# Twenty of 48 weight groups with the activations stationary and 512 weight columns moving, and a token-major residual and norm

## The chip, the cores and the metric

The kernel runs on one core of one Trainium2 chip. The metric is the device time of one execution in microseconds. TensorE (PE, with its weight loads as PEld), VectorE (DVE), ScalarE (ACT) and GpSimd (POOL) each run their own instruction stream; SyncE (SP) issues most DMAs. They are tied together by semaphores only.

## What is computed

One decoder layer on 256 tokens, with 16 meta tokens ahead of them (L = 272), D = 2048, in float32:

```
h  = LN0(concat(meta, x))
proj = h @ w_in        -> cb, cc, cx, q, k, v, o, gates, ga, gb
y_a = cb * conv3(cc * cx);   y_b = sigmoid(o) * rmsnorm(mLSTM(q, k, v)) * mh_norm_w
mix = (sigmoid(ga) * (y_a @ p_a) + sigmoid(gb) * (y_b @ p_b)) @ w_o
h  = LN1(ALPHA * h + mix)
h  = LN2(ALPHA * h + PEER(h))      out = h[:, 16:]
```

PEER scores 8 heads of keys with h @ peer_wq, takes the top 16 experts per head, and gathers 128 rows of peer_u and of peer_v for each token.

## The kernel before

Every weight matrix is cut into groups of 512 columns (GW); there are 48 groups, numbered G, in the order q/k/v heads (0 to 7), conv (8 to 19), ga and p_a in turn (20 to 27), o (28 to 31), gb and p_b in turn (32 to 39), w_o (40 to 43), peer_wq (44 to 47). A group has 2048 rows, in 8 halves of two 128-row tiles. SP loads raw in four chunks of 1 MB (L273). For each half ACT rounds raw to hi in fp32r (split_hi, L623), and DVE forms lo = raw - hi (split_lo, L892), into a ring of four halves (SLOT_N); both walk up to AHEAD = 3 halves into the next group before they do a group's closing work, in program order. The activations are split likewise: xh/xl, yh/yl, mh/ml, hh1/hl1, each feature-major (128 features by tokens, 16 tiles).

PE's group (L342) walks the halves. For each of four blocks nb of 128 weight columns the weights are stationary and the tokens move, 256 or so columns:

```python
mm(o, wh, rh[:, kt, c0:c1], kt == 0, False)
mm(o, wh, rl[:, kt, c0:c1], False, False)
last = mm(o, wl, rh[:, kt, c0:c1], False, kt == KT - 1)
```

That is 8 x 4 x 2 x 3 = 192 matmuls a group, four PSUM banks (0 to 3), and a feature-major result. Each group starts a bank as soon as its last user has read it (blocks_evacuated); the last matmul of blocks 0 to 2 counts block_done, each half counts halves_used.

ACT evacuates ga, o and gb with a sigmoid into sig (L651); DVE multiplies (L1068 for p_a, L1093 for p_b), adds merged, and splits the sum with ACT into mh and ml. w_o's groups add the residual ALPHA*(xh + xl) on DVE into h1pre, feature-major (L1108, L1114).

LN1 then needs tokens on partitions. PE transposes h1pre in 32 blocks (L522), DVE takes bn_stats from PSUM (L924), POOL raises to the power -0.5 (L1312), ACT normalises to xn1 (token-major), PE transposes xn1 back in 32 blocks (L529), ACT applies ln1_g and ln1_b in 32 activations into h32, DVE makes hh1 and hl1 in 1024-column pieces (L1127, L1128). Meanwhile POOL loads g1_bc and b1_bc (issued at L1342) and makes the token-major h1 in four instructions of 2048 columns (L1349, L1350). peer_wq's first group waits for h1t_ready, one piece of four tiles for each two halves. In the peer_wq stage DVE has splits, top-k and the first dot products in one queue. After it come the gathers of PEER: POOL issues the row DMAs, DVE forms dot products from u rows (L1190), ACT makes diagonals, and PE adds v rows with fp32 matmuls of 512 columns.

## Time and profile before

| | |
|---|---|
| three runs | 2584.28, 2585.98, 2592.0 us; median 2585.98 |
| the profiled execution | span 2580.5 us from its first to its last instruction; no time of it beyond the span is printed |
| mean granted TensorE clock | 0.956 |
| PE, PEld busy | 2159.8 us (84%), 1550.6 us (60%) |
| DVE, ACT, POOL busy | 1379.9, 678.6, 651.4 us |
| DMA | 748.91 MB, mean 290 GB/s |

Busy is time in which an engine has an instruction under way; matmuls overlap, so their busy share says little of the pace, and the distance between their starts is read instead. The chain of waits follows the work that ended last back to the start. The first 1262 us are projections and mixing, the rest is PEER's gathers.

### The profile page before, as it was taken

What the parts mean: (1) busy time and instruction counts of PE and PEld (TensorE: products, weight loads), DVE (VectorE), ACT (ScalarE), POOL (GpSimd) and SP (SyncE); (2) the same over time, 40 slices, a digit from 0 to 9 for tenths busy, and PEclk for the clock granted to TensorE, in tenths of its full rate; (3) what the DMA queues carried; (4) which work ended last, traced back from release to release, by engine and by line L of the source; (5) the groups of instructions that cost most, each with busy time, mean ns of one, the idle gap of its engine ahead of it and who ended that gap; (6) DMA issues with size and microseconds to landing.
All of it is one profiled execution on the core that took longest, in us unless ns stands there. A gap on an engine that the chain in (4) does not pass through costs nothing.

```text
span 2580.5 us, 32787 instructions
## 1 busy us (share of the span) xinstructions
PE 2159.8 (84%) x11680; PEld 1550.6 (60%) x11682; DVE 1379.9 (53%) x1969; ACT 678.6 (26%) x1009; POOL 651.4 (25%) x595
## 2 busy tenths in 40 slices
PE   7999999999999999969777767777687767776776
PEld 5898999999999999968633222332233223322222
DVE  5344455554445545557855555555545564566444
ACT  4444443344444444334201111111101110101001
POOL 0000000000000000031454434443454434443432
PEclk9999999999999999989898889989899989989999
DMA  6444455555555555626999999999999999999997
GB/s 174 125 139 138 147 180 183 185 185 179 179 186 188 180 189 170 211 102 237 384 420 395 374 395 422 393 394 396 422 395 400 403 396 422 395 389 403 424 422 288
DMA packets 215094, 748.91 MB, mean 290 GB/s; under 512 B 16736, under 2 KB 66016, under 8 KB 148704
## 3 DMA queue, kind: packets, MB, share of 16 engines
q0 software_dynamic: 74288, 540.05, 51.2%
q1 hardware_dynamic: 140736, 207.96, 24.7%
q8 instruction: 40, 0.66, 0.1%
q14 instruction: 30, 0.25, 0.0%
HBM read 745.87 MB, written 2.10 MB: 290 GB/s over the span
## 4 chain that ended last, share of the span: by engine, by line
PE 53%; DMA 28%; issue 8%; DVE 7%; ACT 1%; POOL 1%; DVEq 0%; POOLq 0%; ACTq 0%
PE ps L340 52%; DMA v_rows<-in_peer_v,idx_v 14%; DMA u_rows<-in_peer_u,idx_u 14%; DVE junk L1190 2%; POOL v_rows L1369 1%; DVE lo L894 1%; DVE st L924 0%; PE ps L395 0%; ACT hi L621 0%; POOL u_rows L1362 0%; ACT h L621 0%; DVE eid L1172 0%; DVE ohv L1169 0%; DVE oh L1165 0%; ACT tok L621 0%
## 5 line engine op out<-in xcount | busy, mean ns | idle before, releaser
L340 PE MATMUL ps<-v_rows,diag 128*128 128x512 f32 x1984 | 942.7, 625 | 353.9 <-DMA v_rows<-in_peer_v,idx_v 198.5
L340 PEld LDWEIGHTS ps<-v_rows,diag 128*128 128x128 f32 x1984 | 377.9, 198 | 917.5 <-issue 524.7
L1190 DVE SCALAR_TENSOR_TENSOR junk<-u_rows,h 128x2048 bf16<-128x2048 f32 x256 | 584.5, 2292 | 529.9 <-DMA u_rows<-in_peer_u,idx_u 528.4
L894 DVE TENSOR_TENSOR lo<-raw,hi 128x1024 fp32r<-128x1024 f32 x384 | 467.0, 1224 | 515.2 <-ACT hi L621 514.8
L340 PE MATMUL ps<-xh,hi 128*128 128x256 f32 (+2 forms) x2048 | 584.6, 285 | 1.5 <-ACT qkv L621 1.3
L340 PE MATMUL ps<-xh,lo 128*128 128x256 f32 (+2 forms) x2048 | 577.9, 282 | 0.0
L340 PE MATMUL ps<-xl,hi 128*128 128x256 f32 (+2 forms) x2048 | 577.2, 282 | 0.0
L621 ACT ACTIVATE hi<-raw 128x1024 fp32r<-128x1024 f32 x384 | 405.3, 1059 | 592.0 <-PE ps L340 581.3
L1369 POOL DMA_INDIRECT v_rows<-in_peer_v,idx_v x256 | 296.7, 1159 | 496.8 <-PE ps L340 430.2
L340 PEld LDWEIGHTS ps<-xh,hi 128*128 128x128 f32 x2048 | 385.9, 188 | 11.5 <-issue 7.2
L340 PEld LDWEIGHTS ps<-xl,hi 128*128 128x128 f32 x2048 | 386.6, 189 | 0.0
L340 PEld LDWEIGHTS ps<-xh,lo 128*128 128x128 f32 x2048 | 385.8, 188 | 0.0
L1362 POOL DMA_INDIRECT u_rows<-in_peer_u,idx_u x256 | 301.6, 1178 | 250.4 <-DVE junk L1190 159.7
L621 ACT ACTIVATE diag<-ident,coef 128x128 f32<-128x128 f32 x256 | 97.6, 399 | 828.7 <-PE ps L340 752.2
L1338 POOL DMA_DIRECT2D keys<-in_peer_keys x1 | 1.4, 1417 | 719.3 <-DVE ml L1099 719.3
L340 PE MATMUL ps<-yh,hi 128*128 128x256 f32 x512 | 145.3, 284 | 0.1
L340 PE MATMUL ps<-yl,hi 128*128 128x256 f32 x512 | 144.9, 283 | 0.0
L340 PE MATMUL ps<-yh,lo 128*128 128x256 f32 x512 | 144.8, 283 | 0.0
L340 PEld LDWEIGHTS ps<-yh,hi 128*128 128x128 f32 x512 | 98.2, 192 | 0.9 <-ACT sig L621 0.9
L340 PEld LDWEIGHTS ps<-yh,lo 128*128 128x128 f32 x512 | 98.2, 192 | 0.0
L340 PEld LDWEIGHTS ps<-yl,hi 128*128 128x128 f32 x512 | 98.2, 192 | 0.0
L340 PE MATMUL ps<-hh,hi 128*128 128x256 f32 x256 | 74.6, 292 | 20.7 <-DVE hl L1128 14.5
(179 smaller groups left out, 1454.0 us busy)
## 6 DMA issues: line engine op xcount, KB each, us to landing
raw<-in_w_in SPq DMA_DIRECT2D x96, 1024.0 KB, 5.2
raw<-in_w_in SPq DMA_DIRECT2D x64, 256.0 KB, 3.2
raw<-in_w_in SPq DMA_DIRECT2D x32, 512.0 KB, 4.6
raw<-in_p_a SPq DMA_DIRECT2D x16, 1024.0 KB, 5.1
raw<-in_p_b SPq DMA_DIRECT2D x16, 1024.0 KB, 5.1
raw<-in_w_o SPq DMA_DIRECT2D x16, 1024.0 KB, 5.1
raw<-in_peer_wq SPq DMA_DIRECT2D x16, 1024.0 KB, 5.1
u_rows<-in_peer_u,idx_u POOLq DMA_INDIRECT x256, 16.2
```

The costliest lines, as they stand in the source:

```text
L340: return nc.tensor.matmul(o, a, b, start=start, stop=stop)
L621: return nc.scalar.activation(o, i, f, **kw)
L894: V.tensor_tensor(lo[:, hh % SLOT_N, :, :], raw[:, hh // 2, 2 * (hh % 2):2 * (hh % 2) + 2, :], hi[:, hh % SLOT_N, :, :].bitcast(F32), ALU. ...
L1190: V.scalar_tensor_tensor(junk[:, k % 2, :], u_rows[k % RING][:, :], 1.0, h1[:, T, :], ALU.mult, ALU.mult, accum_out=dots[:, par_u, k:k + 1 ...
L1338: pool.dma_start(keys[:, :, :], keys_rows).then_inc(S("keys_in"), 16)
L1362: Q.indirect_dma_start(u_rows[k % RING][:, :], None, peer_u, bass.IndirectOffsetOnAxis(ap=idx_u[:, par_u, k:k + 1], axis=0)).then_inc(u_in ...
L1369: Q.indirect_dma_start(v_rows[:, k % RING, :], None, peer_v, bass.IndirectOffsetOnAxis(ap=idx_v[:, par_u, k:k + 1], axis=0)).then_inc(v_in ...
```

## The change

The groups of ga, p_a, gb, p_b and w_o use a new tokens_group: the activations (128 tokens) are stationary, and 512 weight columns of hi or lo move, for two token tiles T. That is 8 x 2 x 2 x 3 = 96 matmuls a group and two banks, 2*pair and 2*pair+1; the result is token-major. Gates use pair 0, products pair 1, w_o alternates. block_done gives way to tile0_done there, and blocks_evacuated counts the remaining groups alone (W_O, W_WQ).

Since w_o contracts over features, each sum of products is transposed back by PE in 8 blocks (sum_blocks, banks 4 and 5), during the next group, and split from PSUM (sum_hi, sum_lo). The residual is formed by PE (16 fp32r matmuls of 128 columns against ident_r per w_o group, banks 4 and 5), scaled by ACT into h1pre, and DVE adds w_o's product; its statistics follow in each group. LN1's first transposes go. xn1 is made in 512-column pieces; h32 becomes two buffers of four tiles' 128 tokens, and hh1/hl1 follow per token tile and piece. POOL's loads of g1_bc and b1_bc wait for the last w_o half. The conv, head, o and peer_wq groups keep their form. Several hardware loops are written out. The diff, cut to its core:

```diff
-        merged = sb("merged", [P, KT, SEQ], F32, a_m)
+        merged = sb("merged", [P, 4, NT, GW], F32, a_m)
...
-        h32 = sb("h32", [P, KT, SEQ], F32, a_y)
+        h32 = sb("h32", [P, NT, 4 * P], F32, a_tmp)
...
+            def tokens_group(G, lh, ll, c0, pair, free, after=None, before=None):
+                for hh in range(HALVES):
+                    if before:
+                        before(hh)
+                    pe.wait_ge(S("hi_ready"), G * HALVES + (hh + 1))
+                    pe.wait_ge(S("lo_ready"), G * HALVES + (hh + 1))
+                    for T in range(NT):
+                        if hh == 0:
+                            free(T)
+                        t0 = c0 + T * P
+                        o = ps[:, 2 * pair + T, :]
+                        for k2 in range(2):
+                            kt = hh * 2 + k2
+                            wh = hi[:, hh % SLOT_N, k2, :]
+                            wl = lo[:, hh % SLOT_N, k2, :]
+                            mm(o, lh[:, kt, t0:t0 + P], wh, kt == 0, False)
+                            mm(o, ll[:, kt, t0:t0 + P], wh, False, False)
+                            last = mm(o, lh[:, kt, t0:t0 + P], wl, False, kt == KT - 1)
+                        if T == NT - 1:
+                            last.then_inc(S("halves_used"), 1)
+                        elif hh == HALVES - 1:
+                            last.then_inc(S("tile0_done"), 1)
+                    if after and hh in after:
+                        after[hh]()
...
+            def sum_blocks(g):
+                pe.wait_ge(S("sum_ready"), g + 1)
+                for nb in range(NB):
+                    for T in range(NT):
+                        last = nc.tensor.transpose(ps[:, 4 + nb // 2, (nb % 2) * SEQ + T * P:(nb % 2) * SEQ + (T + 1) * P],
+                                                   sum_t[:, T, nb * P:(nb + 1) * P], ident[:, :])
+                last.then_inc(S("sum_transposed"), 1)
...
             with pe.Fori(0, 4) as g:
-                group(g * 2 + G_GA, xh, xl, outs)
+                tokens_group(g * 2 + G_GA, xh, xl, META, 0, gate_free(g))
                 pe.wait_ge(S("y_ready"), 4)
-                group(g * 2 + (G_GA + 1), yh, yl, own)
-            with pe.Fori(0, 4) as g:
-                group(g + G_O, xh, xl, outs)
-            with pe.Fori(0, 4) as g:
-                group(g * 2 + G_GB, xh, xl, outs)
+                tokens_group(g * 2 + (G_GA + 1), yh, yl, 0, 1, product_free(g))
+            pe.wait_ge(S("gate_used"), 5 * NT)
+            pe.wait_ge(S("merged_used"), 5 * NT)
+            for g in range(4):
+                group(g + G_O, xh, xl, outs, blocks=W_O + g)
+            pe.wait_ge(S("blocks_evacuated"), W_WQ * NB + BCRED)
+            for g in range(4):
+                tokens_group(g * 2 + G_GB, xh, xl, META, 0, gate_free(4 + g),
+                             {3: lambda: sum_blocks(g - 1)} if g else None)
                 pe.wait_ge(S("y_ready"), 8)
-                group(g * 2 + (G_GB + 1), yh, yl, own)
+                tokens_group(g * 2 + (G_GB + 1), yh, yl, 0, 1, product_free(4 + g))
...
+            def residual(g):
+                if g == 0:
+                    pe.wait_ge(S("merged_lo"), 4)
+                else:
+                    pe.wait_ge(S("res_ready"), NT * g)
+                for T in range(NT):
+                    for nb in range(NB):
+                        o = ps[:, 4 + T, nb * P:(nb + 1) * P]
+                        kt = g * NB + nb
+                        c = slice(META + T * P, META + (T + 1) * P)
+                        mm(o, xh[:, kt, c], ident_r[:, :], True, False)
+                        last = mm(o, xl[:, kt, c], ident_r[:, :], False, True)
+                    last.then_inc(S("res_done"), 1)
+            def wo_free(g):
+                if g == 0:
+                    return gate_free(8)
+                if g == 1:
+                    return product_free(8)
+                return lambda T: pe.wait_ge(S("wo_added"), (g - 2) * NT + T + 1)
+            for g in range(4):
+                tokens_group(g + G_WO, mh, ml, 0, g % 2, wo_free(g),
+                             {1: lambda: sum_blocks(3), 6: lambda: residual(0)} if g == 0 else {2: lambda: residual(g)},
+                             before=merged_wait if g == 0 else None)
...
-                                               xn1[:, T, kt * P:(kt + 1) * P], ident[:, :])
-                last.then_inc(S("xn1_transposed"), 2)
+                for c in range(4):
+                    pe.wait_ge(S("xn1_ready"), T * 4 + c + 1)
+                    for n in range(4):
+                        kt = 4 * c + n
+                        last = nc.tensor.transpose(ps[:, 4 * T + c, n * P:(n + 1) * P],
+                                                   xn1[:, T, kt * P:(kt + 1) * P], ident[:, :])
+                    last.then_inc(S("xn1_transposed"), 1)
...
+            def gates(G, n, pairs):
+                act.wait_ge(S("merged_used"), pairs * NT + NT)
+                for T in range(NT):
+                    tile_wait(G, n, T)
+                    A(sig_t[:, T, :], ps[:, T, :], ACT.Sigmoid).then_inc(S("gate_used"), 1)
+            def sum_hi(g):
+                act.wait_ge(S("sum_transposed"), g + 1)
+                A(mh[:, g * NB:(g + 1) * NB, :].rearrange("p (a b) t -> p a (b t)", a=2), ps[:, 4:6, :], ACT.Copy
+                  ).then_inc(S("merged_hi"), 1)
...
-                act.wait_ge(S("m32_ready"), g + 4)
-                evacuate(g * 2 + G_GA, to_sig, SEQ, ACT.Sigmoid)
+                gates(g * 2 + G_GA, g * 2, g)
...
+            for g in range(4):
+                halves(g * 2 + G_GB, {7: lambda: sum_hi(g - 1)} if g else None)
+                gates(g * 2 + G_GB, g * 2 + N_GB, 4 + g)
...
+            def residual(g):
+                for T in range(NT):
+                    act.wait_ge(S("res_done"), g * NT + T + 1)
+                    A(h1pre[:, T, g * GW:(g + 1) * GW], ps[:, 4 + T, :], ACT.Copy, scale=ALPHA
+                      ).then_inc(S("res_ready"), 1)
+            for g in range(4):
+                halves(g + G_WO, {5: lambda: sum_hi(3), 10: lambda: residual(0)} if g == 0 else
+                       {6: lambda: residual(g)})
...
+                    A(xn1[:, T, c * GW:(c + 1) * GW], h1pre[:, T, c * GW:(c + 1) * GW], ACT.Identity,
+                      scale=rstd[:, T:T + 1], bias=nmr[:, T:T + 1]).then_inc(S("xn1_ready"), 1)
...
+                    act.wait_ge(S("xn1_transposed"), T * 4 + c + 1)
+                    if T * 4 + c >= 2:
+                        act.wait_ge(S("hl1_ready"), T * 4 + c - 1)
+                    for n in range(4):
+                        kt = 4 * c + n
+                        ins = A(h32[:, c % 2, n * P:(n + 1) * P], ps[:, 4 * T + c, n * P:(n + 1) * P],
+                                ACT.Identity, scale=par[:, LN1G, kt:kt + 1], bias=par[:, LN1B, kt:kt + 1])
+                    ins.then_inc(S("h32_ready"), 1)
...
+                for T in range(NT):
+                    dve.wait_ge(S("gate_used"), g * NT + (NT + T + 1))
+                    tile_wait(g * 2 + (G_GA + 1), g * 2 + N_PA, T)
+                    V.tensor_tensor(merged[:, bass.ds(g, 1), T, :].rearrange("p a n -> p (a n)"), ps[:, 2 + T, :],
+                                    sig_t[:, T, :], ALU.mult).then_inc(S("merged_used"), 1)
...
+            def sum_lo(g):
+                dve.wait_ge(S("merged_hi"), g + 1)
+                c = slice(g * NB, (g + 1) * NB)
+                V.tensor_tensor(ml[:, c, :].rearrange("p (a b) t -> p a (b t)", a=2), ps[:, 4:6, :],
+                                mh[:, c, :].rearrange("p (a b) t -> p a (b t)", a=2).bitcast(F32), ALU.subtract
+                                ).then_inc(S("merged_lo"), 1)
+            for g in range(4):
+                halves(g * 2 + G_GB, {8: lambda: sum_lo(g - 1)} if g else None)
                 halves(g * 2 + (G_GB + 1))
...
+                if g:
+                    dve.wait_ge(S("sum_transposed"), g)
+                for T in range(NT):
+                    dve.wait_ge(S("gate_used"), (4 + g) * NT + (NT + T + 1))
+                    tile_wait(g * 2 + (G_GB + 1), g * 2 + N_PB, T)
+                    V.tensor_tensor(sum_t[:, T, :], ps[:, 2 + T, :], sig_t[:, T, :], ALU.mult
+                                    ).then_inc(S("merged_used"), 1)
+                dve.wait_ge(S("merged_used"), (4 + g) * NT + 2 * NT)
+                V.tensor_tensor(sum_t[:, :, :], sum_t[:, :, :], merged[:, g, :, :], ALU.add).then_inc(S("sum_ready"), 1)
+            for g in range(4):
+                halves(g + G_WO, {6: lambda: sum_lo(3)} if g == 0 else None)
+                c = slice(g * GW, (g + 1) * GW)
+                for T in range(NT):
+                    tile_wait(g + G_WO, g + N_WO, T)
+                    dve.wait_ge(S("res_ready"), g * NT + T + 1)
+                    V.tensor_tensor(h1pre[:, T, c], ps[:, 2 * (g % 2) + T, :], h1pre[:, T, c], ALU.add
+                                    ).then_inc(S("wo_added"), 1)
+                for T in range(NT):
+                    dve.wait_ge(S("wo_added"), g * NT + T + 1)
+                    ins = V.bn_stats(st[:, T, g, :], h1pre[:, T, c])
+                chain.link(ins)
...
+                chain.link(V.bn_aggr(mv[:, T, :], st[:, T, :, :].rearrange("p a b -> p (a b)")))
+                V.tensor_scalar(rstd[:, T:T + 1], mv[:, T, 1:2], EPS, None, ALU.add).then_inc(S("ln1_stats"), 1)
...
+            for T in range(NT):
+                for c in range(4):
+                    n = T * 4 + c
+                    dve.wait_ge(S("h32_ready"), n + 1)
+                    c4 = slice(4 * c, 4 * c + 4)
+                    blocks = h32[:, c % 2, :].rearrange("p (a t) -> p a t", a=4)
+                    chain.link(V.tensor_copy(hh1[:, c4, T * P:(T + 1) * P], blocks))
+                    V.tensor_tensor(hl1[:, c4, T * P:(T + 1) * P], blocks,
+                                    hh1[:, c4, T * P:(T + 1) * P].bitcast(F32), ALU.subtract
+                                    ).then_inc(S("hl1_ready"), 1)
...
-            pool.wait_ge(S("merged_ready"), 4)
+            pool.wait_ge(S("sum_transposed"), 4)
             pool.dma_start(keys[:, :, :], keys_rows).then_inc(S("keys_in"), 16)
-            pool.wait_ge(S("h1pre_ready"), KT)
```

## Rows read from the trace of the kernel before

**Rows 1.** Page, part 4: share of the span by line in the chain of waits.

```profile
PE ps L340 52%; DMA v_rows<-in_peer_v,idx_v 14%; DMA u_rows<-in_peer_u,idx_u 14%; DVE junk L1190 2%; POOL v_rows L1369 1%; DVE lo L894 1%; DVE st L924 0%; PE ps L395 0%; ACT hi L621 0%; POOL u_rows L1362 0%; ACT h L621 0%; DVE eid L1172 0%; DVE ohv L1169 0%; DVE oh L1165 0%; ACT tok L621 0%
```

**Rows 2.** Windows: span, busy PE, PEld, DVE, ACT, POOL, PEclk, DMA share, GB/s.

```profile
590.00:774.00 184.00, 183.88 (x1538) 182.84 (x1537) 83.73 (x80) 80.66 (x89) 0.00 (x0) 1.00 0.55 182
...
1280.00:2560.00 1280.00, 940.53 (x1986) 377.83 (x1986) 689.95 (x1038) 140.33 (x321) 578.59 (x518) 0.93 0.98 402
```

**Rows 3.** Chain in order of time, 560 to 1285 us: start, length, what.

```profile
590.18 45.98 PE ps L340 x384
```

**Rows 4.** Timeline at the seams of the stages: start, length, instruction.

```profile
567.32 0.39 PE L340 MATMUL ps<-xh,hi 128*128 128x256 f32 x1
...
751.38 0.38 PE L340 MATMUL ps<-xh,hi 128*128 128x256 f32 x1
...
841.93 0.39 ACT L621 ACTIVATE sig<-ps 128x256 f32<-128x256 f32 x1 [0.32 <-PE ps L340]
...
1024.55 0.38 PE L340 MATMUL ps<-mh,hi 128*128 128x256 f32 x1
...
1117.03 0.28 PE L340 MATMUL ps<-mh,lo 128*128 128x256 f32 x1
```

**Rows 5.** Timeline, matmul starts: 19 from 110.62, 8 from 1100.11; loads from 2479.90.

```profile
110.62 0.29 PE L340 MATMUL ps<-xh,hi 128*128 128x272 f32 x1
...
112.88 0.28 PE L340 MATMUL ps<-xh,hi 128*128 128x256 f32 x1
...
1100.11 0.28 PE L340 MATMUL ps<-mh,lo 128*128 128x256 f32 x1
...
1100.95 0.28 PE L340 MATMUL ps<-mh,hi 128*128 128x256 f32 x1
...
2479.90 0.19 PEld L340 LDWEIGHTS ps<-v_rows,diag 128*128 128x128 f32 x1
...
2482.48 0.19 PEld L340 LDWEIGHTS ps<-v_rows,diag 128*128 128x128 f32 x1 [0.24 <-issue]
```

**Rows 6.** Timeline, the four transposes of a head's result.

```profile
104.37 0.42 PEld L465 LDWEIGHTS ps<-ident,hm 128*128 128x128 f32 x4 [1.30 <-DVE hm L1007]
```

**Rows 7.** Page, parts 5 and 6: splits and loads; timeline: one wait for lo.

```profile
L894 DVE TENSOR_TENSOR lo<-raw,hi 128x1024 fp32r<-128x1024 f32 x384 | 467.0, 1224 | 515.2 <-ACT hi L621 514.8
...
L621 ACT ACTIVATE hi<-raw 128x1024 fp32r<-128x1024 f32 x384 | 405.3, 1059 | 592.0 <-PE ps L340 581.3
...
raw<-in_w_o SPq DMA_DIRECT2D x16, 1024.0 KB, 5.1
...
1196.85 0.35 PE L340 MATMUL ps<-hh,hi 128*128 128x256 f32 x1 [2.66 <-DVE lo L894]
```

**Rows 8.** Timeline of LN1.

```profile
1122.99 2.49 DVE L924 BATCH_NORM_STATS2 st<-ps 128x6 f32<-128x512 f32 x4 [3.20 <-PE ps L522]
...
1128.96 4.01 ACT L621 ACTIVATE xn<-ps,nmr,rstd 128x2048 f32<-128x2048 f32 x2 [13.43 <-DVE nmr L930]
...
1134.55 11.27 ACT L621 ACTIVATE h<-ps,par 128x128 f32<-128x128 f32 x32 [1.59 <-PE ps L529]
...
1140.23 4.49 POOL L1349 TENSOR_TENSOR h<-xn,g_bc 128x2048 f32<-128x2048 f32 x1
1141.67 3.61 DVE L1127 CAST hh<-h 128x1024 fp32r<-128x1024 f32 x1 [11.98 <-ACT h L621]
...
1145.31 5.40 DVE L1128 TENSOR_TENSOR hl<-h,hh 128x1024 fp32r<-128x1024 f32 x1
1150.63 0.68 DVE L1127 CAST hh<-h 128x1024 fp32r<-128x1024 f32 x1
...
1150.77 0.58 PE L340 MATMUL ps<-hh,hi 128*128 128x256 f32 x1 [14.51 <-DVE hl L1128]
...
1151.35 1.22 DVE L1128 TENSOR_TENSOR hl<-h,hh 128x1024 fp32r<-128x1024 f32 x1
```

**Rows 9.** DMA issues: size, us from issue to landing.

```profile
b_bc<-in_ln_b POOLq DMA_DIRECT2D x1, 1024.0 KB, 6.9
```

More of the change, by code:

```diff
@@ L61 @@
 GROUPS = 48
+W_O, W_WQ = 20, 24
+N_PA, N_GB, N_PB, N_WO = 1, 8, 9, 16
 QN = 2
@@ L340, in mm, with group @@
                 return nc.tensor.matmul(o, a, b, start=start, stop=stop)
-            def group(G, rh, rl, cols, after=None, before=None, bank=None):
+            def group(G, rh, rl, cols, after=None, before=None, bank=None, blocks=None):
                 for hh in range(HALVES):
@@ L1085, in _ @@
                 chain.end(4)
-            with dve.Fori(0, 4) as g:
-                halves(g * 2 + G_GB)
-                halves(g * 2 + (G_GB + 1))
-                chain.loop(g, 1)
-                for nb in range(NB):
-                    block_wait(g * 2 + (G_GB + 1), nb)
-                    V.tensor_tensor(t_y[:, nb, :], ps[:, nb, 0:SEQ], sig[:, nb, :], ALU.mult
-                                    ).then_inc(S("blocks_evacuated"), 1)
-                dve.wait_ge(S("blocks_evacuated"), g * 2 * NB + ((G_GB + 2) * NB + BCRED))
-                chain.link(V.tensor_tensor(t_y[:, :, :], t_y[:, :, :], merged[:, bass.ds(g * NB, NB), :], ALU.add))
-                dve.sem_inc(S("m32_ready"), 1)
-                dve.wait_ge(S("hi_part"), g + 9)
-                V.tensor_tensor(ml[:, bass.ds(g * NB, NB), :], t_y[:, :, :], mh[:, bass.ds(g * NB, NB), :].bitcast(F32),
-                                ALU.subtract).then_inc(S("merged_ready"), 1)
-                chain.end(4)
@@ L1103, in _ @@
-            with dve.Fori(0, 4) as g:
-                halves(g + G_WO)
-                chain.loop(g, 1)
-                for nb in range(NB):
-                    block_wait(g + G_WO, nb)
-                    ins = V.scalar_tensor_tensor(blk(h1pre, g, nb), res(xh, g, nb), ALPHA, ps[:, nb, 0:SEQ],
-                                                 ALU.mult, ALU.add)
-                    ins.then_inc(S("blocks_evacuated"), 1)
-                dve.wait_ge(S("blocks_evacuated"), g * NB + ((G_WO + 1) * NB + BCRED))
-                chain.link(V.memset(nbest[:, :], 0.0))
-                for nb in range(NB):
-                    V.scalar_tensor_tensor(blk(h1pre, g, nb), res(xl, g, nb), ALPHA, blk(h1pre, g, nb),
-                                           ALU.mult, ALU.add).then_inc(S("h1pre_ready"), 1)
-                chain.end(4)
+            def sum_lo(g):
[4 more added lines that the diff above has]
+                                ).then_inc(S("merged_lo"), 1)
```

115 lines of the change are left out of this document (51 added, 64 removed).

## The prediction

> **What bounds the kernel now.** I read the chain that ended last first. Over the whole span PE holds 53% of it, nearly all on the matmul line; the two gathers' DMAs hold 28%, all in the last half [rows 1]. So there are two regimes. Up to about 1262 us the weights are split into two parts and multiplied; from 1280 us on the row gathers run with the DMA engines 98% busy, while in the projection stage PE is busy all the time and the DMA engines 55% [rows 2]. The change touches only the first regime, and the second starts when the first is over: it can move, and I keep its length. In the chain of the first regime two groups of matmuls take 45.98 us without a foreign piece [rows 3]; the largest hole is LN1, between w_o and peer_wq. So what counts is the pace of matmuls in the 20 converted groups, what PE gets in addition, and the hole at LN1.
>
> The converted stages last, by their first matmuls [rows 4]: ga and p_a 567.32 to 751.38 = 184.1 us for 8 groups; gb and p_b from the last o block (its sigmoid begins at 841.93, 0.32 us after its matmuls, so 841.6) to 1024.55 = 182.9 for 8; w_o to 1117.03 + 0.28 = 92.8 for 4. Together 459.7 us for 20 groups of 192 matmuls, 119.7 ns each, which agrees with 45.98/384. (A few records are missing; the durations of 0.28 us are latencies, the distance between starts is the pace.)
>
> **The matmuls.** 192 instructions of 256 columns become 96 of 512. At the full clock, which was granted there [rows 2], 256 columns are 106.7 ns, so 13 ns of each are something else. What becomes of them is the question. Three widths help. 256 columns of mh stand 120 ns apart [rows 5]. Between the two rows of 272 and 256 columns in a head group lie 18 steps in 2.26 us, 125.6 ns each [rows 5]. The fp32 matmuls with 512 columns (two passes each, a weight load each): 2.58 us for 6, 430 ns, 215 ns a pass [rows 5]. Of three readings that I hold against them:
> - Shared reading: a weight column costs what a moving column costs, and together they come at 3.2 columns per ns. 384/3.2 = 120.0, 400/3.2 = 125.0: within 0.6 ns of both rows. At 512, 640/3.2 = 200 ns is under 213.3, so the stream alone decides and the pace is that of the 512 pass, 215 to 217.
> - A fixed part per instruction: 13.3 ns at 256, 12.3 at 272, about 12.5: 225.8 ns at 512.
> - A price by the column: 0.469 (256) or 0.462 ns (272): 240 ns at 512, nothing gained. For it speaks the o stage, where 256 columns of xh went at 90.2 us/768 = 117.5 ns [rows 4], which makes the step to 272 columns steeper (0.51 ns a column instead of 0.35); against it the fp32 passes, which show no such part.
>
> I take 216.5 ns, by the 512 row: 20 x 96 x 216.5 = 415.7 us, **-44.0**. Ends: 215 (-46.9) and 240 (+1.1).
>
> What the trace shows is 120 ns for 256 columns [rows 5]. The Trainium skill, TensorE: Matmul & The Clock Gate, section Back-to-back issue gap, gives N/2.4 + 2.5 ns at the full clock: 109.2 at 256 and 215.8 at 512. The 256 row disagrees and the 512 pass agrees; if its 109.2 held before, the change would save only 0.25 us a group, an estimate by that page.
>
> **What PE gets in addition.** sum_blocks: 4 x 8 transposes of 128 columns; the weight loads of four took 0.42 us [rows 6], 105 ns each: **+3.4**. residual: 4 x 16 matmuls of 128 columns against the identity, in fp32r, of which the trace has none. The nearest row is the transpose, 105 to 110 ns: 64 x 110 = **+7.0**. Ends: 66 ns (53.3 + 12.5), 4.2 us; twice the nearest, 14 us. Nothing hides either, as PE is the bound. h1pre's 32 transposes go; LN1 below has them.
>
> **Stage seams.** Now PE goes from group to group block by block, while the last block is still being read: ga's first matmul is at 567.32 and o's at 751.38 without a drain. The change puts three full drains: before ga (DVE's last conv product), before o (the last product of p_a, 512 columns, 0.63 us as half a lo subtraction of 1.224 [rows 7]), before gb (ACT's last sigmoid, ended at 842.32 while PE had gone on at 841.6 [rows 4]). About 0.6 + 0.8 + 0.7 = **+2.1**; ends 0 and 4. Within the stages the pairs of banks alternate, and a product or a gate has a whole group of 21 us.
>
> **The added waits elsewhere.** The splits run up to 4 halves ahead of PE. A half takes ACT 1.06 and DVE 1.22 us [rows 7] against 2.6 for PE. Behind DVE's wait for the second token tile are queued two products and the sum (0.63 + 0.63 + 1.22 us), or in w_o two adds and two statistics (0.62 each), and then the lo of the fourth half, which PE wants 7.8 us after the seam: ready by about 4.1. sum_hi and residual stand in ACT's queue behind splits already asked for; PE is then at the half before, with three split ones to go. I cost all this at nothing; its cover is those three halves. SP's loads land in 5.1 us [rows 7] and have a group's time. If the cover were gone, a wait for lo of 2.66 us would stand at a seam, as once in the router stage, under DVE's other work there [rows 7].
>
> **LN1.** Before: last w_o matmul ends 1117.31, first peer_wq matmul 1150.77: 33.5 us [rows 4, 8]. In it: adds and 16 transposes up to the statistics at 1122.99, these and rstd to 1128.96, xn and its transposes to 1134.55, 20 of the 32 h activations to 1141.67, then the CAST, 3.61, and the subtraction, 5.40 [rows 8]. Later the same two shapes took 0.68 and 1.22 [rows 8]: in the slow case POOL's h1 products of 4.5 us were running, one from 1140.23 to 1144.72, and the CAST that began inside it ended 0.56 us after it [rows 8].
>
> After, counted from the end of w_o: add of tile 1 to 0.9; two statistics to 2.1 (2.49/4 each); aggregate, rstd on POOL and nmr to 3.9 (the rows leave 1.0 us of 5.97 beside eight statistics; POOL's share and the other tile's aggregate are no longer hidden under them, 1.8 taken); xn1 in 512 columns, 0.6 each (4.01/8 and a little more for the shorter form), tile 0 to 6.3 and tile 1 to 8.8. POOL needs g_bc and b_bc: issued at about 0.3 and 0.9, the second landed 6.9 us after that [rows 9], 7.8. Its four products then last to 25.8, and to 27.3 with a DVE instruction let in at each seam. h32 costs ACT 11.27/32 = 0.35 each, 1.41 a chunk, from 8.8; but its buffer holds two chunks, so it waits for DVE. DVE gets in one instruction per seam of POOL: cast 0 at 12.3, subtraction 0 at 16.9, cast 1 at 21.9, subtraction 1 at 27.3 to 27.9. Chunks 2, 3 and 4 follow at ACT's pace (28, 29.3, 30.7) and the fifth hl is ready at 31.8. peer_wq starts at 31.9: **-1.6**. The saving of transposes and statistics, some 14 us, is then lost behind POOL. Without that mutual exclusion the fifth hl comes at 8.8 + 5 x 1.41 + 1.1 = 17, -16.4. Worse end: one more POOL product's length lost, +3.
>
> That the two engines exclude each other is what the rows of 3.61 and 5.40 us show. The Trainium skill, SBUF: State Buffer, section SBUF: two separate sides, calls the pair of ports shared by VectorE and GpSimd "an exclusive lock, not a bandwidth split", for the whole instruction. The trace agrees.
>
> **Sum.** -44.0 + 3.4 + 7.0 + 2.1 - 1.6 = **-33.1**. The span of 2580.5 becomes 2547.4. The median of the runs shown, 2585.98, lies 5.5 above that span; I keep that distance: 2552.9.
>
> **Rivals.**
> 1. The fixed part stays at each instruction: 1920 x 225.8 = 433.5, -26.2 in place of -44.0: 2570.7. For it: 272 columns are slower than 256 by nearly the columns' own 6.7 ns (5.6). Against: the fp32 passes.
> 2. The slower side: the price goes by the column. Matmuls +1.1, the additions of 12.5 stay, LN1 -1.6: 2598.0. It decides from 234 ns per matmul on, where 20 groups save no more than the additions. For it the o stage's 117.5, against it the 512 passes.
> 3. DVE's small casts are not held up by POOL in LN1: 14.8 us more than forecast are saved, 2538.1. Against it the two long instructions.
> 4. Splits come late at every group's seam, since two or three 512-wide instructions now stand before them: 20 x 2.66 = 53.2, 2606; slower from 13 such seams on. Against it the cover of 7.8 us.
>
> **Chances.** Forecast 0.52, rival 1 0.22, rival 2 0.10, rival 3 0.10, rival 4 0.06. About 0.3%, 7.8 us, is what a measurement of this kernel can tell from no change. Faster by more: forecast, 1 and 3, 0.84, less 0.01. Rivals 2 and 4 at part of their price pass through the band: within 0.05, slower 0.12. The range takes in rival 3 nearly whole and rival 1 with the higher price of the residual matmuls (2577): 2536 to 2578; rivals 2 and 4 are left out.
>
> **What would show it.** Starts of the 512-column fp32r matmuls 215 to 217 ns apart (226 for rival 1, 240 for 2), a group near 20.8 us; residual matmuls near 110 ns; no idle PE above 1 us inside ga to w_o; three seams of about 0.7. In LN1 DVE's casts and subtractions of a few us each while POOL makes h1, and 32 us from w_o to peer_wq. From 1280 us on the same length. I am wrong if the group takes over 21.2 us, if LN1 takes under 25, or if the gather stage takes up what came before it.

## The result, and the profile after

The changed kernel took 2579.74 us (median of 12 runs, 2571.93 to 2585.84) beside 2586.69 us for the kernel before on the same chip (12 runs): ratio 0.9969, interval 0.9957 to 0.9982. It is faster by 7 us, where 33 were forecast, and lies outside the range 2536 to 2578. A second series of the same kernel (below) gave 0.9973. Its profiled execution has a span of 2577.4 us, against 2580.5.

The chain of waits of the changed kernel, in order of time (start, length, what; L348 is the matmul line, L538 the transposes of sum_blocks):

```profile
570.35 176.30 PE ps L348 x768
746.65 0.94 issue
747.59 90.50 PE ps L348 x768
838.11 0.39 ACT sig L702
838.55 55.39 PE ps L348 x240
893.93 0.87 PE ps L538 x8
894.81 44.04 PE ps L348 x192
...
1023.87 86.08 PE ps L348 x412
```

PE still runs without a hole through each stage, as before, and the transposes cost 0.87 us a group. The pace is what falls short: 176.30 us for 768 matmuls is 229.6 ns each, where 216.5 was taken. By the sign that the prediction set itself, a group over 21.2 us, it was wrong: with x stationary a group took 22.2 us, with y or m 21.8. Stage by stage, from first matmul to first matmul, against [rows 4, 8]:

| stage | before | after | change |
|---|---|---|---|
| start to ga | 567.3 | 570.3 | +3.0 |
| ga, p_a, seam to o | 184.1 | 177.2 | -6.8 |
| o | 90.2 | 90.5 | +0.3 |
| seam, gb, p_b, three sum_blocks | 182.9 | 179.3 | -3.6 |
| w_o, sum_blocks, residual | 92.8 | 95.3 | +2.5 |
| LN1 | 33.5 | 31.7 | -1.8 |
| router stage | 128.4 | 129.9 | +1.5 |
| gather stage | 1301.4 | 1303.2 | +1.7 |

About half of the first line is the seam at ga; the rest lies ahead of anything changed, and the time up to head 0's qkv differed between executions by up to 3 us. The 1.5 us of the router stage have no cause that was found: in four profiles with the changed kernel's code there (this one, e12, e15, e16) it took 129.9 to 131.0 us. The matmuls of the converted groups alone, with the seams, transposes and residual taken out, gave 7.8 us back in ga and p_a, 6.8 in gb and p_b, 5.4 in w_o: 20.0 us in place of 44.0.

The timeline of the changed kernel shows two paces within one kernel (start, length, instruction; xh and xl are the projections' input, mh is w_o's):

```profile
571.61 0.40 PE L348 MATMUL ps<-lo,xh 128*128 128x512 f32 x1
...
578.55 0.39 PE L348 MATMUL ps<-lo,xh 128*128 128x512 f32 x1
...
1104.79 0.39 PE L348 MATMUL ps<-lo,mh 128*128 128x512 f32 x1
...
1112.27 0.39 PE L348 MATMUL ps<-lo,mh 128*128 128x512 f32 x1
```

Between the first two rows lie 30 steps, 231.3 ns each; between the last two 33 steps, 226.7 ns each. The lengths of 0.39 us are latencies. Both are far from 216.5. The clock is not the reason: the windows of the changed kernel (columns as in [rows 2]) show it fully granted, 2.4 GHz:

```profile
570.00:746.00 176.00, 175.65 (x766) 143.97 (x767) 82.89 (x71) 83.01 (x81) 0.00 (x0) 1.00 0.57 187
...
1280.00:2560.00 1280.00, 935.40 (x1982) 375.45 (x1982) 687.85 (x1035) 140.35 (x321) 568.05 (x517) 0.94 0.98 401
```

The weight loads (PEld, the second busy time of a row) are now under way for 144 us of 176, where it was 183 of 184: they no longer fill the stage, and the pace still is not that of the fp32 pass. The second row is the gather stage, which is what it was.

LN1 went as the prediction's script had it. Timeline of the changed kernel:

```profile
1120.87 4.51 POOL L1472 TENSOR_TENSOR h<-xn,g_bc 128x2048 f32<-128x2048 f32 x1 [4.45 <-DMA b_bc<-in_ln_b]
1123.27 2.39 DVE L1248 CAST hh<-h 128x512 fp32r<-128x512 f32 x1 [6.67 <-ACT h L702]
1125.46 4.56 POOL L1473 TENSOR_TENSOR h<-h,b_bc 128x2048 f32<-128x2048 f32 x1
1125.70 4.86 DVE L1249 TENSOR_TENSOR hl<-h,hh 128x512 fp32r<-128x512 f32 x1
...
1130.49 4.71 DVE L1248 CAST hh<-h 128x512 fp32r<-128x512 f32 x1
...
1140.02 0.41 DVE L1248 CAST hh<-h 128x512 fp32r<-128x512 f32 x1
1140.47 0.69 DVE L1249 TENSOR_TENSOR hl<-h,hh 128x512 fp32r<-128x512 f32 x1
...
1144.34 0.58 PE L348 MATMUL ps<-hh,hi 128*128 128x256 f32 x1 [21.14 <-DVE hl L1249]
```

One DVE instruction gets in per POOL product: the casts take 2.39 and 4.71 us and the subtraction 4.86 beside POOL, 0.41 and 0.69 us once it is over.

### The profile page after: what moved, and what is told of

The parts are those of the page before. It is cut to its first block, busy times and chain, and to the rows that moved or that the text cites. A ratio compares the mean times of both kernels' runs of the same rounds, so it can differ in the third digit from the quotient of the medians.

```text
span 2577.4 us, 28511 instructions
## 1 busy us (share of the span) xinstructions
PE 2148.0 (83%) x9824; PEld 1462.0 (57%) x9826; DVE 1382.2 (54%) x1933; ACT 684.1 (27%) x1007; POOL 649.7 (25%) x596
## 4 chain that ended last, share of the span: by engine, by line
PE 53%; DMA 28%; issue 8%; DVE 7%; POOL 2%; ACT 2%; DVEq 0%; POOLq 0%; ACTq 0%
PE ps L348 52%; DMA v_rows<-in_peer_v,idx_v 15%; DMA u_rows<-in_peer_u,idx_u 13%; DVE junk L1312 1%; POOL v_rows L1492 1%; POOL u_rows L1485 1%; DVE lo L1004 1%; ACT hi L702 0%; DVE hl L1249 0%; PE ps L433 0%; DVE hh L1248 0%; DVE st L1037 0%; DVE eid L1294 0%; DVE ohv L1291 0%; DVE oh L1287 0%
## 5 line engine op out<-in xcount | busy, mean ns | idle before, releaser
L348 PE MATMUL ps<-v_rows,diag 128*128 128x512 f32 x1984 | 940.6, 624 | 359.1 <-DMA v_rows<-in_peer_v,idx_v 205.0
L348 PEld LDWEIGHTS ps<-v_rows,diag 128*128 128x128 f32 x1984 | 377.0, 198 | 921.4 <-issue 519.1
L348 PE MATMUL ps<-xh,hi 128*128 128x256 f32 (+2 forms) x1536 | 440.4, 287 | 2.5 <-ACT qkv L702 1.3
L348 PE MATMUL ps<-xh,lo 128*128 128x256 f32 (+2 forms) x1536 | 435.5, 284 | 0.0
L348 PE MATMUL ps<-xl,hi 128*128 128x256 f32 (+2 forms) x1536 | 434.8, 283 | 0.0
L348 PEld LDWEIGHTS ps<-xh,hi 128*128 128x128 f32 x1536 | 290.2, 189 | 12.3 <-issue 8.6
L348 PEld LDWEIGHTS ps<-xl,hi 128*128 128x128 f32 x1536 | 290.7, 189 | 0.0
L348 PEld LDWEIGHTS ps<-xh,lo 128*128 128x128 f32 x1536 | 289.9, 189 | 0.0
L348 PE MATMUL ps<-hi,xh 128*128 128x512 f32 x256 | 101.7, 397 | 1.8 <-DVE t_y L1161 1.3
L348 PE MATMUL ps<-lo,xh 128*128 128x512 f32 x256 | 100.6, 393 | 0.0
L348 PE MATMUL ps<-hi,xl 128*128 128x512 f32 x256 | 100.5, 393 | 0.0
L348 PE MATMUL ps<-hi,yh 128*128 128x512 f32 x256 | 99.6, 389 | 0.0
L348 PE MATMUL ps<-hi,yl 128*128 128x512 f32 x256 | 99.6, 389 | 0.0
L348 PE MATMUL ps<-lo,yh 128*128 128x512 f32 x256 | 99.6, 389 | 0.0
L348 PE MATMUL ps<-hh,hi 128*128 128x256 f32 x256 | 75.5, 295 | 25.5 <-DVE hl L1249 21.1
```

The source lines that it names most:

```text
L348: return nc.tensor.matmul(o, a, b, start=start, stop=stop)
```

## The experiments

Four theories of the pace stood at the start. F: a part of 13.3 ns is fixed per instruction of the fp32r kind. S: the shared reading of the prediction. W: the change of the stationary tile sets it. B: the banks or the traffic of other engines do.

**Matmuls alone.** A program of matmul sections only, on tiles of the kernel's sizes.

> A kernel with matmuls alone: it computes nothing of the layer and writes sums of products of x. Sections of 192 matmuls, each accumulating in one bank, with the layouts of the real kernel: activations moving with 256 columns from x (row pitch 272, start 16) and from y (pitch 256), 272 from x, then activations stationary with 512 columns of hi/lo moving, for x and y; then y again with alternating banks, with one stationary tile for all, with 384, 256 and 128 moving columns, in fp32, with ScalarE and VectorE working beside it, and last bf16 with 512 and 256. Theory F (a fixed part of 13.3 ns per fp32r matmul, whatever its width): y 256 at 120.0, 384 at 173.3, 512 at 226.7 ns, 128 at 66.7 or held up by the weight load at 109; alternating banks change nothing. Theory S (weight and moving columns share a read path at 3.2 columns per ns, my prediction's): 512 at 216 if nothing runs beside it, 226.7 only with ScalarE and VectorE at work. Theory W (the part is the change of the stationary tile): about 216 with one stationary tile for all. Theory B (accumulation in one bank): 216 with alternating banks. bf16 tells whether it belongs to fp32r: then 512 at 214 to 216. If the 232 ns of x as stationary come of its start at column 16, the section of x from column 0 stands at 226.7; if of the row pitch, at 232.

Its timeline (ys, xs: tiles stored as mh and as xh are; the two f32 rows at 310 and 321 are true fp32, all others with f32 are fp32r; a row of the timeline joins neighbours that write and read the same tiles, and xN is their number):

```profile
149.78 0.39 PE L115 MATMUL ps<-lo,xs 128*128 128x512 f32 x1
...
157.42 0.39 PE L115 MATMUL ps<-lo,xs 128*128 128x512 f32 x1
...
172.71 0.39 PE L115 MATMUL ps<-lo,ys 128*128 128x512 f32 x1
...
178.83 0.39 PE L115 MATMUL ps<-lo,ys 128*128 128x512 f32 x1
...
264.67 0.33 PE L115 MATMUL ps<-lo,ys 128*128 128x384 f32 x1
...
265.19 0.33 PE L115 MATMUL ps<-lo,ys 128*128 128x384 f32 x1
...
279.83 0.28 PE L115 MATMUL ps<-hi,ys 128*128 128x256 f32 x1
...
280.43 0.40 PE L115 MATMUL ps<-hi,ys 128*128 128x256 f32 x2
...
310.87 1.88 PE L115 MATMUL ps<-hi,ys 128*128 128x512 f32 x4
...
321.17 1.02 PE L115 MATMUL ps<-hi,ys 128*128 128x512 f32 x2
...
404.80 15.49 PE L115 MATMUL ps<-bfa 128*128 128x512 bf16 x71
...
426.75 5.51 PE L115 MATMUL ps<-bfa 128*128 128x256 bf16 x49
```

Steps between the pairs: xs 7.64/33 = 231.5 ns; ys 512 columns 6.12/27 = 226.7; 384 columns 0.52/3 = 173.3; 256 columns 0.60/5 = 120.0; fp32 10.30/24 = 429.2, by time two passes of 214.6; bf16 512 columns (15.49 - 0.38)/70 = 215.9 and 256 columns (5.51 - 0.27)/48 = 109.2. (The trace has 192 fp32 instructions for the 96 matmuls of that section: a matmul in fp32 is two such instructions, four passes in all.) In fp32r three widths lie 13.3 ns above columns/2.4, the fp32 pass and bf16 1.3 to 2.6 above it; 128 fp32r columns took 111 ns, no less than the transposes' 105 to 110. Sections with alternating banks and with ScalarE and VectorE at work beside it gave 226.7 as well, so F holds, and S and B fall. The section with one stationary tile throughout gave 226.7 too, but its trace has 96 weight loads for 96 matmuls, so it left nothing out and does not test W. What speaks against W is the fp32 instruction: its load lasts as long (190 ns, fp32r 188 to 192), and it stands 2.5 ns above its two passes' columns (429.2 against 1024/2.4). What the fixed part consists of is not shown.

Why S had fitted can be read here as well. The 272 columns of the prediction were xh's and the 256 were mh's. On tiles of one kind, xs from column 0, 192 matmuls took 24.19 us with 272 columns and 22.78 with 256 (sections from 102.34, 126.53 and 149.31 us): 126.0 and 118.6 ns, a step of 7.4 and not of 5.6. What parts the two kinds is the next experiment.

**Where the tile starts.** The xs rows asked why a tile of the x kind is 5 ns slower.

> Matmuls alone again; it computes nothing of the layer. Fp32r, 512 weight columns moving past 128 activation columns, with the activation tiles at a row pitch of 256, 264, 272, 288, 320, 384 and 512 columns and starts at column 0, 16, 32 and 64; then 256 activation columns moving, at the same pitches. In the run before x (pitch 272) stood at 231.5 ns stationary and at 117.5 ns moving, y (pitch 256) at 226.7 and 120.0, and the start made no difference. Theory A (it is the address of a tile relative to the other operand's, so anything that is not a multiple of 128 columns): starts 16, 32 and 64 at pitch 256 and all pitches but 256, 384 and 512 stand near 231, and move at 117 to 118. Theory B (the step from tile to tile): pitch alone decides, starts at pitch 256 all stand at 226.7.

Timeline of that program, stationary tiles of 128 columns starting at 0 and at 16 of a pitch of 256, then the same as moving tiles of 256 columns:

```profile
59.83 0.39 PE L106 MATMUL ps<-lo,xs 128*128 128x512 f32 x1
...
60.51 0.39 PE L106 MATMUL ps<-lo,xs 128*128 128x512 f32 x1
...
83.76 0.40 PE L106 MATMUL ps<-lo,xs 128*128 128x512 f32 x1
...
84.46 0.39 PE L106 MATMUL ps<-lo,xs 128*128 128x512 f32 x1
...
300.06 0.28 PE L106 MATMUL ps<-xs,lo 128*128 128x256 f32 x1
...
300.78 0.28 PE L106 MATMUL ps<-xs,lo 128*128 128x256 f32 x1
...
324.86 0.28 PE L106 MATMUL ps<-xs,lo 128*128 128x256 f32 x1
...
325.57 0.28 PE L106 MATMUL ps<-xs,lo 128*128 128x256 f32 x1
```

0.68/3 = 226.7 against 0.70/3 = 233 ns stationary, 0.72/6 = 120.0 against 0.71/6 = 118.3 moving. Of eleven stationary layouts the five whose tiles all start at a multiple of 64 columns gave 226.7 to 227.0 over their 96 matmuls, the other six 230.9 to 233.4; theory A had the direction right and its 128 columns wrong. So x, with 16 columns ahead of its tokens and a pitch of 272, is fast as moving and slow as stationary: by these prices its groups go from 192 x 117.5 = 22.56 us to 96 x 231.5 = 22.2, next to nothing, and y's and m's from 23.04 to 21.76. A pitch of 320 for x was not tried in the kernel.

**POOL out of LN1's way.** Four kernels: a wait that holds POOL's h1 products until the splits are made, or the same products in pieces of 256 columns, each in both kernels.

```diff
+            pool.wait_ge(S("hl1_ready"), 8)          # e2, changed kernel
+            pool.wait_ge(S("h1t_ready"), 4)          # e3, kernel before
-                chain.link(Q.tensor_tensor(h1[:, T, :], xn1[:, T, :], g1_bc[:, :], ALU.mult))
+                for c in range(8):                   # e4 and e6; the b1_bc add likewise
+                    k = slice(c * 256, (c + 1) * 256)
+                    ins = Q.tensor_tensor(h1[:, T, k], xn1[:, T, k], g1_bc[:, k], ALU.mult)
```

> The changed kernel, with POOL's four h1 products held back until DVE has made the last hl1 (eight pieces). Theory P (POOL and DVE exclude each other for whole instructions, and this eats the gain of LN1): DVE's casts take 0.4 and its subtractions 0.6 to 0.7 us, w_o to peer_wq falls from 31.7 to 17 to 19 us, ratio to before 0.9969 - 0.0055 = about 0.991, if the splits of peer_wq's first group, which now meet POOL's 18 us, keep their cover of three halves. Rival (the gain is lost further on: the top-k and first dot products bound the router stage, or the gathers start no earlier): LN1 falls to 17 to 19 but peer_wq to the first v product grows from 129.9 by as much, ratio 0.997. Second rival (ACT's 40 activations bound LN1): it falls by less than 5.

> The kernel before, with POOL's four h1 products held back until the last of the four hl1 pieces is made. Theory P: of the 9.0 us of the first cast and subtraction 1.9 remain, LN1 falls from 33.5 to 26 to 27, ratio 0.997. That would put as much in reach without the change as the whole change gave. Rival (lost in the router stage): ratio 1.000.

> The changed kernel with POOL's h1 in 32 instructions of 256 columns in place of four of 2048, at the same point. If the exclusion lasts for one whole instruction, each of DVE's ten on the path now waits up to 0.6 us in place of 4.5: w_o to peer_wq 20 to 24 us. If POOL wins every time it asks, or has a large fixed time per instruction, it stays near 31.

> The kernel before with POOL's h1 in 32 instructions of 256 columns in place of four of 2048. If the gain of the same edit on the changed kernel (LN1 31.7 to 20.4 us, ratio 0.991) was POOL's lock alone, which both kernels have, it comes here too: w_o to peer_wq from 33.3 to about 27 (cast and subtraction from 9.0 to 2.5), ratio near 0.9975. If the change is what makes the difference (in the kernel before only two DVE instructions stood behind POOL, in the changed one ten), the gain here is no more than 6.5 us, and the pair after against before, both with pieces, is 0.9935. Rival, from the late POOL in the kernel before, which gave nothing (0.9998): the router stage takes it back, ratio 1.000.

| kernel | LN1 | router stage | ratio to before |
|---|---|---|---|
| changed | 31.7 | 129.9 | 0.9969 |
| changed, POOL held (e2) | 17.4 | 134.9 | 0.9925 (0.9905 to 0.9945) |
| changed, pieces (e4) | 20.4 | 129.0 | 0.9910 (0.9885 to 0.9934) |
| before, POOL held (e3) | 26.9 | 136.3 | 0.9998 (0.9985 to 1.0011) |
| before, pieces (e6) | 26.6 | 129.4 | 0.9972 (0.9962 to 0.9983) |

The times are us of each stage; those of the kernel before are 33.5 and 128.4. Holding POOL shows the 14 us of LN1 that the mutual exclusion costs, and a third of it (in the kernel before all of it) is lost again in the router stage. The chains of waits show where: the held products, 5.5 us each there, now meet the splits of peer_wq's first group (e2, then e3):

```profile
1136.93 21.11 DVE lo L1004 x4
...
1153.15 15.79 DVE lo L894 x3
```

A split takes 5.3 us in place of 1.2, and PE waits for it: the cover of three halves that the expectation of e2 named did not hold. h1 itself was not late: in e2 it was ready 26 us after the first peer_wq matmul, the first dot product came 69 us after it. Pieces cost little in either stage. In the kernel before they alone gave 0.9972, as much as the whole change gave without them. Timeline of LN1 with pieces in the changed kernel:

```profile
1121.54 6.33 POOL L1474 TENSOR_TENSOR h<-xn,g_bc 128x256 f32<-128x256 f32 x8 [3.78 <-DMA b_bc<-in_ln_b]
1126.34 0.94 DVE L1248 CAST hh<-h 128x512 fp32r<-128x512 f32 x1
1127.32 1.09 DVE L1249 TENSOR_TENSOR hl<-h,hh 128x512 fp32r<-128x512 f32 x1
1127.94 7.03 POOL L1478 TENSOR_TENSOR h<-h,b_bc 128x256 f32<-128x256 f32 x7
```

A DVE instruction now waits for one short POOL instruction: 0.94 and 1.09 us, not 4.71 and 4.86. It was put to use below.

**Seams and residual.** DVE adds xh and xl into a tile, so that PE needs 8 fp32 transposes a group in place of 16 fp32r matmuls; and PE waits for each bank it is about to write instead of for all.

```diff
-                        mm(o, xh[:, kt, c], ident_r[:, :], True, False)
-                        last = mm(o, xl[:, kt, c], ident_r[:, :], False, True)
+                        last = nc.tensor.transpose(ps[:, 4 + T, nb * P:(nb + 1) * P],
+                                                   xsum[:, nb, T * P:(T + 1) * P], ident[:, :])
-            pe.wait_ge(S("merged_used"), 5 * NT)
+                pe.wait_ge(S("merged_used"), 4 * NT + max(nb - 1, 0))
...
```

> The changed kernel with two costs of it made smaller: the residual is summed by DVE (xh + xl, one instruction a group) and transposed by PE in 8 blocks in place of 16 matmuls, and the three seams wait per bank in place of for all banks. POOL's h1 as in the changed kernel. If both costs lie on the path as counted (residual 7.1 us for 64 at 111 ns, seams 1.4 + 1.0 + 0.5 us), w_o's stage falls from 95.3 to 91.7 us and the seams to 0.2 each: 6.0 us together, ratio 0.9969 - 0.0023 = 0.9946. If the seams are caused by ScalarE's table load or by DVE's products rather than by PE's wait for all banks, they stay.

Measured 0.9949 (0.9935 to 0.9963). The seams all but went: from the last matmul's start to the next stage's first there are 0.40 us at ga in place of 1.61, and under 0.25 at o and gb in place of 1.33 and 0.75, so they were PE's wait for all banks. Chain of waits at w_o:

```profile
1032.89 0.87 PE ps L587 x8
1033.76 10.90 PE ps L349 x48
1044.67 0.87 PE ps L587 x8
1045.54 21.81 PE ps L349 x96
```

A residual is 0.87 us. w_o took 91.73 us instead of 95.27: the 3.5 us and 4 x 0.87 make 7.0 for the 64 residual matmuls, 110 ns each. 21.81 us for 96 matmuls is the 227 ns again.

**All together.** e7's edits, the pieces, xn1 of the second tile made between h's chunks, and POOL started only after five hl (e8) or freely (e11).

> Those two edits, POOL's h1 in pieces of 256 columns and held back until the fifth hl1, and ScalarE making the second token tile's xn1 between the h32 pieces in place of ahead of them. LN1: xn1 up to the fifth piece 5 x 0.72, five h32 pieces of 1.41, DVE 1.1: 4.9 + 3.6 + 7.1 + 1.1 = 15 to 17 us in place of 31.7. Then POOL's pieces meet the splits of the router stage: with 0.5 us each they should cost nothing (129 us), by the 134.9 us of the late POOL they may cost up to 5. Ratio 0.9969 - 0.0023 - 0.0062 = 0.988; 0.990 if the router stage takes 5 back.

> The kernel of e8 without holding POOL back: its pieces begin as soon as the first tile's xn1 is there. Each of DVE's ten instructions on the path then waits for one piece (about 0.5 us) and LN1 takes 3 us more than the 17.4 of e8, while the router stage gains what POOL no longer does in it, at most 1 us. Ratio 0.9897 to 0.991. If xn1's new order is what helped in e8 and not the hold, LN1 stays at 17.4.

e8 took 2554.55 us, ratio 0.9897 (0.9883 to 0.9911), with 17.4 us of LN1 and a router stage of 129.8; e11 0.9896 (0.9881 to 0.9910), with 18.5 and 129.2. The hold is worth nothing in the total. Both are 1.0% below the kernel before and 0.7% below the changed one. Most of that is the pieces: they alone gave 0.9910 (e4), and the rest is not clear of that interval.

**The w_o part undone.** The changed kernel with w_o, residual and LN1 as before.

```diff
-                tokens_group(g + G_WO, mh, ml, 0, g % 2, wo_free(g),
-                             {1: lambda: sum_blocks(3), 6: lambda: residual(0)} if g == 0 else {2: lambda: residual(g)},
+                group(g + G_WO, mh, ml, own, {1: lambda: sum_blocks(3)} if g == 0 else None,
...
```

> The changed kernel with w_o, the residual, LN1 and their feature-major form as before; ga, p_a, gb and p_b keep the new form, the sums are transposed back. By the stages read from the trace, the w_o part of the change is worth: matmuls 384 x 226.7 ns against 92.8 us, -5.7; residual +7.1; LN1 -1.7; undone, one more seam ahead of w_o, about 0.7. Sum of the part: about -1.0, so undone the kernel stays where the change is: ratio 0.997, w_o's stage 93 to 94.5 us, LN1 33.4. If instead the whole gain is in w_o and LN1, ratio 1.000; if the residual on PE costs more than its 7.1 us, 0.995.

> The same with POOL's h1 in pieces of 256 columns. LN1 as in the kernel before with pieces, 26.5 us, where the changed kernel with pieces has 20.4: once POOL is out of the way the w_o part is worth 1.0 + 6 us, so this stands at 0.991 + 0.0025 = 0.9935. If LN1's gain is lost in the router stage, it stands level with the changed kernel in pieces, 0.991.

> The changed kernel itself, on the same chip as the three above. By its twelve runs it stands at 0.9969 with an interval of 0.9957 to 0.9982; this tells the variants' differences to it apart from that of the day. The new profile also tells whether the first 90 us (1.5 later in the first profile), the router stage (129.9) and the gathers (1303.1) are the change's or the execution's: without a cause in the change they come out as in the kernel before (128.4 and 1301.4), or as in the variants so far (129 to 130 and 1295 to 1298).

e9: 1.0035 (1.0022 to 1.0048); e10: 1.0005 (0.9995 to 1.0015); e12: 0.9973 (0.9964 to 0.9981). Up to the router e9 went as expected (w_o 94.0 us, LN1 33.9), and then the gather stage, which no edit touches, took 1316.8 us in e9 and 1312.6 in e10 against 1300.4 in e12. I had not expected this. The waits of VectorE in that stage name it. "issue" is idle time in which an engine waits for nothing that the profile shows, and ahead of the dot products there were 14.7 us of it in e9 and 14.6 in e10, 1.2 or 1.3 in every other kernel. Timeline of e9, VectorE:

```profile
1444.30 0.23 DVE L1268 TENSOR_SCALAR g_all<-pexp,prs 128x16 f32 x1 [0.22 <-DVE prs L1267]
1451.36 2.29 DVE L1281 SCALAR_TENSOR_TENSOR junk<-u_rows,h 128x2048 bf16<-128x2048 f32 x1 [6.83 <-issue]
...
1627.29 2.29 DVE L1281 SCALAR_TENSOR_TENSOR junk<-u_rows,h 128x2048 bf16<-128x2048 f32 x1 [7.11 <-issue]
```

These are the first and second turn of VectorE's gather loop. The queue of instruction loads, from the DMA view of e9 between 1440 and 1500 us:

```profile
q14 instruction: 4, 0.03, 0.2%
```

The changed kernel has none there; from 1100 us to the end e9 and e10 have 30 such packets each, every other kernel 20 or 21. The queue does not say which engine's instructions they are; that they are VectorE's is read from the time. While VectorE stands, POOL gets no free u buffer and the DMA engines run dry (windows of e9; last two columns DMA share and GB/s):

```profile
1440.00:1450.00 10.00, 0.00 (x0) 0.00 (x0) 3.14 (x10) 1.75 (x4) 0.00 (x0) 0.50 0.99 411
1450.00:1460.00 10.00, 5.68 (x7) 2.52 (x8) 8.64 (x8) 1.28 (x4) 2.29 (x1) 0.50 0.29 103
```

**Moving the loop in the program.** Theory: the stall comes from where the loop lies. The edit adds only instructions that do no work, in VectorE's idle time at 13 to 20 us.

```diff
             V.memset(v_tok[:, :, HV:HV + 1], 1.0)
+            for _ in range(16):        # 64 in e14; 32 and 64 in the changed kernel, e15 and e16
+                set_apart(dve)
```

> The kernel with the w_o part undone, and 16 semaphore increments more in VectorE's program, in its idle time at 13.3 to 20 us of the start, which move VectorE's gather loop 16 instructions on. With w_o undone the trace showed 4 packets of the queue of instructions between 1440 and 1500 us and 5 more to 1640 us, and beside each of the first two turns of that loop a dot product that VectorE started 6.8 us late on 'issue', 14.7 us in all against 1.3 in the other kernels. Placement theory: those stalls come from where the loop lies in the program, not from w_o. Then a shift that moves the loop off the bad place gives 'issue' 1.3 us, a gather stage of 1301 us instead of 1316.8 and a total near 2582 us, ratio 0.998. Rival (it hangs on the data or the order of work of the w_o part): the shift changes nothing, 'issue' 14.7 us, ratio 1.0035. 16 places may be too few to leave the bad place: then this run shows the rival's numbers and the one with 64 decides.

> The same with 64 increments. Placement theory: 'issue' ahead of VectorE's dot products 1.3 us, gather stage near 1301 us, ratio 0.998; that number is then what the kernel of this change is worth without its w_o part. Rival: 14.7 us and ratio 1.0035.

> The changed kernel with 32 increments at the same place. Placement theory: the shift can move its gather loop onto such a bad place or not; if 'issue' goes to about 14.7 us, the total goes up by 14 us (ratio 1.003), if it stays at 1.3 us the total stays (ratio 0.997). Nothing between the two. Rival: 0.997 with 1.3 us whatever the shift.

> The changed kernel with 64 increments. As with 32: 0.997 and 1.3 us of 'issue', or 1.003 and 14.7 us; at least one of the shifted kernels is to change its state if placement is the cause.

The same dot product in e13 (timeline):

```profile
1440.93 2.29 DVE L1283 SCALAR_TENSOR_TENSOR junk<-u_rows,h 128x2048 bf16<-128x2048 f32 x1 [0.42 <-issue]
```

e13: gather stage 1301.2 us, "issue" 1.2 us, ratio 0.9975 (0.9965 to 0.9985). e14: "issue" 1.2 us, ratio 0.9988 (0.9978 to 0.9997), with a gather stage of 1308.1 in its profile; where its 7 us went I did not find. e15: 0.9980 (0.9968 to 0.9993), e16: 0.9972 (0.9962 to 0.9981). Sixteen idle instructions took 15 us off: the placement theory holds for e9, and the rival (the w_o part's work) falls. The changed kernel stayed at its time under both shifts, so it shows no such stall by chance; that one of them would turn bad was expected wrongly.

With e13 the part can be priced: 0.9975 without the w_o part, 0.9969 to 0.9980 with it (four series). In the stages it is worth 2 us (seam, w_o and LN1 together 128.7 in e13, 127.0 in the changed kernel), in the total nothing that can be told. With pieces its stages gain more: w_o and LN1 take 121.6 us in e10 and 115.7 in e4; the totals of these two do not compare, as the stall is in e10's.

## Why the prediction was wrong

- **The matmuls, -44.0: the step that failed.** The price of 216.5 ns came from a pass of 512 columns of fp32, a different kind of instruction. The shared reading fitted 256 and 272 columns within 0.6 ns and is false: at 384 columns it would give 512/3.2 = 160 ns, e1 shows 173.3. What fits is rival 1's rule, a fixed part per instruction; its 225.8 measured 226.7. The objection that the prediction raised against it, the fp32 passes, was no objection, as e1 shows the fp32r, fp32 and bf16 kinds side by side: the part belongs to fp32r. On top of rival 1, x as stationary costs 231.5: 768 x 231.5 + 1152 x 226.7 = 439.0 us, -20.7, close to the profile's -20.0. So rival 1's 2570.7 us was missed as well, by 9 us. The hint was in the prediction itself: xh moved at 117.5 where mh took 120.0, and I used it for the rival by the column only.
- The Trainium skill, TensorE: Matmul & The Clock Gate, section Back-to-back issue gap, gives N/2.4 + 2.5 ns for an isolated matmul at the full clock, 109.2 and 215.8 ns. In a stream of matmuls e1 measured just that for bf16 (109.2 and 215.9). For fp32r the runs show 120.0 and 226.7, and the measurement decides.
- **sum_blocks, +3.4:** 4 x 0.87 = 3.5. Right. **Residual, +7.0:** 7.0 by e7. Right.
- **Seams, +2.1:** 1.4 at ga (from the last conv matmul to the first of ga, through DVE's last product), 1.0 at o, 0.5 at gb: about 2.9, a little over, inside the ends 0 and 4.
- **The added waits at nothing:** right; no hole inside a stage, rival 4 did not come.
- **LN1, -1.6:** -1.8, with first matmul 31.7 us after w_o against 31.9, and for the reason given: e2 and e4 took POOL out of the way and 11 to 14 us of it went. That it agrees to 0.2 us is luck, as the same code took 31.1 to 32.4 in four profiles. Rival 3 fell. The Trainium skill, SBUF — State Buffer, section SBUF: two separate sides, calls the pair of ports that VectorE and GpSimd share an exclusive lock for a whole instruction. The pieces bear it out: 4.86 us become 1.09.
- **The gather stage unchanged:** +1.7 in the profiled pair, -1.0 in e12. Right within its scatter; e9 shows that such a stage can move by 15 us for a reason outside it.

The working then sums to -20.0 + 3.5 + 7.0 + 2.9 - 1.8 = -8.4, and the medians say -7.0. The range was too narrow for this: the price was unknown between 215 and 240 ns, which is 48 us of time, and its upper edge stood for 216.5 ns + 25.1 us/1920 = 229.6 ns. The mean came out at 439.0 us/1920 = 228.6, so that hardly anything was left for the seams and for what the stages outside the sum added in this pair of profiles (start +1.6 without the seam, router +1.5, gathers +1.7).

## What to carry to other kernels

Price a matmul by rows of its own kind and layout: the same 512 columns cost 216 ns in bf16, 215 per fp32 pass (of which a matmul has four), 227 in fp32r, and 231 to 233 in fp32r with a stationary tile off the 64-column grid. So halving the count of fp32r matmuls gives back 13 ns for each one saved, and 3.5 where the activation lies off that grid. Before shortening a chain of small VectorE instructions, look what POOL runs beside it, and cut that into pieces; to move it to another time only moves the wait, if VectorE has work there too. When a stage that an edit doesn't touch gets longer, read the idle time on "issue" and the queue of instruction loads, and shift the code before believing the edit.

## What the runs showed of the hardware that I had not expected

- fp32r: columns/2.4 + 13.3 ns at 256, 384 and 512 columns (120.0, 173.3, 226.7); bf16 at 256 and 512 and the fp32 pass at 512 stay within 2.6 ns of columns/2.4 (109.2, 215.9, 214.6).
- The start of a tile matters in both roles and with opposite signs: off the multiples of 64 columns 231 to 233 ns instead of 226.7 stationary (512 columns moving), 117.8 to 118.9 instead of 120.0 moving (256 columns).
- At two turns of its gather loop VectorE stood for 6.83 and 7.11 us on "issue", with four packets of instruction loads beside gathers that kept the DMA engines 99% busy, and this cost the kernel 15 us. Moving the loop by 16 instructions made the stalls go. Which places are bad was not mapped.
- VectorE and GpSimd took turns by whole instructions: beside POOL instructions of 5.5 us a split of 1.2 us took 5.3 (e2), beside pieces of about 0.8 us a subtraction of 0.7 us took 1.09 (e4).
